# Activation table loads written by hand, each behind the last activation of the other table's group

## What was changed

`preload_act_table_set` emits one table load where it stands, whether any activation of that table follows or not. Five loads in the prologue, six in each of the 19 steps and three behind the barrier are written by hand; the compiler then adds none. In a step the six stand outside the conditions on the window, so they are in the steps 0, 1 and 16 to 18 too. The order of everything else is kept.

```diff
@@ -653,6 +653,9 @@
 
         def act_program(e):
             act = lambda out, i, f, **kw: e.activation(out=out, in_=i, func=f, **kw)
+            table = lambda name: e.preload_act_table_set(name)
+            SILU, EXPLN, SIGMOID, SQRT = ("silu_and_others", "natural_log_exp_and_others", "sigmoid_and_others",
+                                          "sqrt_and_others")
 
             def norm_stats(t):
                 e.wait_ge(S(f"x{t % 4}"), 16 * (t // 4 + 1))
@@ -791,6 +794,7 @@
                     gbank(("yt", n, c)).bitcast(BF16)[:, 0:512].rearrange("p (a b) -> p a b", b=128),
                     AF.Copy, scale=gnw[:, 0:1]).then_inc(gfree(("yt", n, c)), 1)
 
+            table(SILU)
             for t in range(NT):
                 norm_stats(t)
                 if t > 0:
@@ -799,12 +803,14 @@
                     tap3(t - 9)
                 if t >= 11:
                     silu(t - 11)
+            table(SIGMOID)
             norm_copy(NT - 1)
             tap3(7)
             f2 = lambda ap: ap.rearrange("p a b -> p (a b)")
             pbg = psum[:, LX, :].rearrange("p (c n) -> p c n", n=32)
             e.wait_ge(S("bg_done"), NT)
             act(beta[:], pbg[:, :, 0:16], AF.Sigmoid).then_inc(S("beta_done"), 1)
+            table(EXPLN)
             e.wait_ge(S("t1_done"), 1)
             act(ab, t1, AF.Abs).then_inc(S("ga"), 1)
             e.wait_ge(S("ga"), 1)
@@ -884,6 +894,8 @@
                     osquare(2 * w2 + 1, 0)
                 if 0 <= w1 < NW:
                     eexp(2 * w1 + 1, 1, 1)
+                table(SILU)
+                if 0 <= w1 < NW:
                     x_up(2 * w1, 2)
                 if 1 <= w1 < NW:
                     silu(8 * w1 + 7)
@@ -981,16 +997,19 @@
                     e.wait_ge(S("sc_free_d"), q - 1)
                 act(scrB[:, hb], pbank(sbk[q % 2][3]), AF.Silu).then_inc(S("sc_free_a"), 1)
 
+            table(SQRT)
             for t in range(NT):
                 out_stats(0, t)
                 mid_stats(t)
                 if t >= 2:
                     h2_copy(t - 2)
+            table(SILU)
             h2_copy(14)
             h2_copy(15)
             for j in range(16):
                 for nb in range(4):
                     sc_evict(j, nb)
+            table(SQRT)
             e.wait_ge(S("sc_y"), 64)
             for t in range(NT):
                 out_stats(1, t)
```

## What the kernel has to compute

```python
def rms_norm(x, w):
    y = xf * lax.rsqrt(jnp.mean(xf * xf, axis=-1, keepdims=True) + NORM_EPS)
    return y * w

def gated_deltanet_mixer(h, w_in, conv_w, a_log, dt_bias, norm_w, w_out):
    qkv, z, b_logit, a_logit = jnp.split(h @ w_in, ...)
    qkv = jax.nn.silu(causal_depthwise_conv(qkv, conv_w))
    q, k, v = jnp.split(qkv, [GDN_QK, 2 * GDN_QK], axis=-1)      # q, k are L2-normed
    beta = jax.nn.sigmoid(b_logit)
    g = -jnp.exp(a_log) * jax.nn.softplus(a_logit + dt_bias)
    o = chunked_gated_delta_rule(q, k, v, g, beta)               # exp of cumulated g, triangular solve,
    gate = jax.nn.silu(z)                                        # scan of the state over the chunks
    return (rms_norm(o, norm_w) * gate) @ w_out

def short_conv_mixer(h, w_in, conv_w, w_out):
    u, b_gate, c_gate, z = jnp.split(h @ w_in, 4, axis=-1)
    y = b_gate * causal_depthwise_conv(c_gate * u, conv_w)
    return (y * jax.nn.silu(z)) @ w_out

def reference(x, ...):
    for i in range(DEPTH):                                       # DEPTH = 2
        h = rms_norm(x, pre_norm_w[i])
        y = (gated_deltanet_mixer, short_conv_mixer)[i % 2](h, ...)
        x = x + rms_norm(y, post_norm_w[i])
    return x
```

## Where the time went without the edit

| what | value |
|---|---|
| time, median of 3 runs | 1703.58 us (1694.23 to 1703.67) |
| span of the profiled execution, slowest core | 1700.0 us |
| PE busy | 1522.8 us (90%) |
| ACT busy | 1008.2 us (59%) |
| PE, ACT busy from 250 to 700 us | 408.95 us, 416.28 us |
| delta rule steps | from about 87 to 985 us |

### Its profile

The page is one execution under the profiler, slowest core; times in us unless marked ns, Lnnn a source line. Parts: engine busy times, 40 slices in busy tenths (PEclk is TensorE's granted clock), DMA queues, the critical chain, the costliest instruction groups (busy, mean ns, idle before and its releaser), DMA issues.

```text
span 1700.0 us, 43338 instructions; the slowest of 8 cores (1685.6 to 1700.0 us)
## 1 busy us (share of the span) xinstructions
PE 1522.8 (90%) x13372; PEld 851.7 (50%) x13372; DVE 1048.9 (62%) x1657; ACT 1008.2 (59%) x2354; POOL 948.7 (56%) x1697
## 2 busy tenths in 40 slices
PE   2568899989999898899997789999999999999997
PEld 2335555556556555566555534444444444444443
DVE  2657888888888887888887525553444433444221
ACT  4758899899999899899998723441111111111211
POOL 5657877787777877777777422233433333333233
PEclk9889999999999999999999878889999999999999
DMA  8433100100000102100005054344432121211242
GB/s 197 92 51 51 27 3 3 27 3 2 3 2 3 27 3 33 21 3 2 3 4 94 8 137 125 124 124 85 82 58 50 26 51 26 51 25 26 87 156 104
DMA packets 33533, 84.74 MB, mean 50 GB/s; under 512 B 3872, under 2 KB 4128, under 8 KB 33312
## 3 DMA queue, kind: packets, MB, share of 16 engines
q0 software_dynamic: 20496, 37.82, 14.0%
q1 hardware_dynamic: 12816, 44.15, 8.0%
HBM read 103.00 MB, written 16.78 MB: 70 GB/s over the span
## 4 chain that ended last, share of the span: by engine, by line
PE 56%; ACT 16%; issue 12%; POOL 8%; DVE 5%; DMA 2%; POOLq 1%; ACTq 1%; DVEq 0%; SPq 0%
PE psum L219 54%; ACT L655 3%; ACT ex L655 3%; DVE cacc L1000 2%; ACT X L655 2%; PE psum L220 2%; ACT oj L655 1%; ACT yT L655 1%; ACT cacc L655 1%; DMA wn<-pre_norm_w 1%; ACT bv L655 1%; ACT vn L655 1%; POOL rk L1400 1%; POOL qd L1466 1%; POOL sq L1372 1%
## 5 line engine op out<-in xcount | busy, mean ns | idle before, releaser
L1000 DVE SCALAR_TENSOR_TENSOR cacc<-psum,gcw,cacc 128x512 f32<-128x512 f32 x384 | 283.8, 746 | 36.4 <-ACT cacc L655 25.8
L219 PE MATMUL psum<-yT,scwa 128*128 128x512 bf16 x1024 | 226.6, 384 | 1.5 <-ACT yT L967 1.5
L219 PE MATMUL psum<-yT,gw 128*128 128x512 bf16 x1024 | 222.3, 379 | 0.0
L655 ACT ACTIVATE scrB<-psum 128x512 f32<-128x512 f32 x64 | 38.2, 597 | 290.5 <-PE psum L219 290.5
L219 PE MATMUL psum<-hT,yT 128*128 128x512 bf16 x768 | 198.5, 405 | 4.5 <-POOLq L170 2.6
L1000 DVE SCALAR_TENSOR_TENSOR U<-psum,E_l,U 128x512 bf16<-128x512 f32 x192 | 143.2, 746 | 37.5 <-PE psum L219 36.3
L219 PEld LDWEIGHTS psum<-yT,scwa 128*128 128x128 bf16 x1024 | 101.2, 99 | 125.0 <-issue 14.9
L1001 DVE TENSOR_TENSOR sc_cu<-psum,scrA 128x512 f32<-128x512 f32 x64 | 44.3, 693 | 191.0 <-PE psum L219 188.0
L219 PEld LDWEIGHTS psum<-yT,gw 128*128 128x128 bf16 x1024 | 100.0, 98 | 121.0
L1001 DVE TENSOR_TENSOR Mb<-psum,mask 128x512 bf16<-128x512 f32 x192 | 131.8, 687 | 34.8 <-PE psum L219 34.5
L1000 DVE SCALAR_TENSOR_TENSOR sc_t<-sc_cu,sc_cw,sc_t 128x512 f32<-128x512 f32 x128 | 96.2, 751 | 72.8 <-POOL sc_t L1670 66.2
(11 more groups left out here) (167 smaller groups left out, 3550.8 us busy)
## 6 DMA issues: line engine op xcount, KB each, us to landing
xs<-x SPq DMA_DIRECT2D x16, 512.0 KB, 4.4
scwa<-w_sc POOLq DMA_DIRECT2D x32, 256.0 KB, 6.6
mid<-xs SPq DMA_DIRECT2D x16, 512.0 KB, 5.2
xs<-mid SPq DMA_DIRECT2D x16, 512.0 KB, 3.3
gw<-w_sc POOLq DMA_DIRECT2D x32, 256.0 KB, 6.6
out<-xs SPq DMA_DIRECT2D x16, 512.0 KB, 2.6
AQ<-x SPq DMA_DIRECT2D x8, 512.0 KB, 5.8
yT<-x SPq DMA_DIRECT2D x8, 512.0 KB, 6.0
```

What stands on the lines that cost most here:

```text
L219: mm = lambda out, l, r, start=True, stop=True: e.matmul(out, lhsT=l, rhs=r, start=start, stop=stop)
L655: act = lambda out, i, f, **kw: e.activation(out=out, in_=i, func=f, **kw)
L1000: stt = lambda o, a, s, b, op0, op1: e.scalar_tensor_tensor(out=o, in0=a, scalar=s, in1=b, op0=op0, op1=op1)
```

## On the chip

New time over old: 1.0426, so slower.

The changed kernel took 1793.76 us (median of 5 runs, 1768.44 to 1908.84) against 1703.67 us for the kernel before beside it. The ratio is 1.0426, with a 95% interval from 1.0375 to 1.0478: slower by about 73 us, where 1720 us was forecast.

What follows compares the result with a forecast made beforehand. TensorE and ScalarE were taken to bound the delta rule steps together, TensorE alone behind the barrier. 1703.6 + 14.5 (edges) + 5 (steps) - 3 (prologue) = 1720 us, range 1705 to 1737.

Steps and rivals of the forecast that it cites:

- +5 us on all the full steps together: Full delta rule steps: activations between a load's new and old place come 1.28 us later, part returning as waits; +5 us.
- idle time ahead of the loads: ScalarE's idle time before loads is small, at most about 0.8 us a step, 11.2 us for all 103 loads.
- The chain over vn and the state: Steps: the vn copy stands behind a load; the state copy hanging on it already waits 1.65 us; within the +5 us.
- the 19 extra loads: Nearly all in the steps at the two ends, 122 loads against 103; together +14.5 us.
- 7 at the start: Step 0: the statistics of window 0 stand behind six loads, 7.7 us, delaying TensorE; about 7 us.
- 7.5 at the end: Six loads after step 18's copy before the barrier, about 6 us, and two more in step 17, perhaps 1.5 us.
- the prologue's earlier loads: Prologue: loads moved ahead of their waits give back about 3 us.
- The extra loads in the steps ahead of that: Step 17: two more loads ahead of the last square cost perhaps 1.5 us.
- The price of a load: Each table load on ScalarE takes 1.28 us; six in a row take 7.7 us.

## Afterwards

### Why the prediction was wrong

**The main cause.** The changed kernel is slower because in every full step of the delta rule a table load of 1.28 us now runs ahead of activations whose results TensorE is about to need, where before it ran behind them, in time in which TensorE had work. Such activations are the copies of X (the running result of the triangular inverse), of vn (the new values of the scan) and of the state. In eleven full steps on one core TensorE's waits for ScalarE's copies of X rose from 3.2 to 37.7 us and those for vn from none to 19.9 us; most waits of other kinds fell, and the eleven steps grew by 44.9 us, 4.1 a step. The number of loads in them is the same. With the loads written by hand but back at their activations the kernel took 1.002 times the time before, and with them early but the 19 superfluous ones left out 1.034 times, of 1.043 for the full change.

**What the prediction said of the steps, and where it failed.** It put +5 us on all the full steps together; over the 15 steps from the first window's copy into rowsT to the last one's they lost 57.4 us. This is the term that was mis-sized, by more than ten times. It rested on two readings. One was right: there was hardly any idle time ahead of the loads to be filled (11.2 us for all 103), so little was to be won. The other was the error: of the activations between a load's new and old place, which all come 1.28 us later, it priced one only, the vn copy, and that one only by way of the state that hangs on it. It did not ask for each of them how soon TensorE needs the result, and the copies of X, behind four of the six loads, it did not price at all. Nor would the sum of the waits have told it: 3.2 us of waits for X in eleven steps says that X comes in time, not by how much. The start times of the two engines say that. In the kernel before, vn was written from 759.19 to 759.80 us, with the load on ScalarE from 759.82 on, and TensorE's first matmul with vn began at 760.05, right behind its matmul before and without a wait. That quarter of a microsecond was no slack: in the changed kernel, where TensorE stood waiting for vn, the matmul began 0.25 us behind the end of the copy as well. So the slack was none, and a load of 1.28 us ahead of vn made TensorE wait for 1.43 us. At the other such vn copy of a step mostly 0.80 us lay between copy and matmul, and the wait that came was 0.58 us.

**The chain over vn and the state.** The prediction named it: a later vn makes the state later, for which ScalarE already waited. It holds in kind, as ScalarE's waits for the state rose from 8.8 to 17.1 us in the eleven steps. But it was taken as the only one. With just the two loads at the vn copies early, the eleven steps grew by 12.8 us; with just the four others early, by 28.5 us, and there TensorE waited for X. Exchanging one single load with one copy of X in each step cost 0.75 us a step on the core that the traces here are read on and 0.91 on the median of the eight, and 0.77% of the time (0.57 to 0.97).

**Any result that TensorE is waiting for counts.** With the loads early but behind the copies of X and vn, the kernel still took 1.0127 times the time before, and TensorE waited 15.3 us for the copy of the state that stood behind a load instead. Put behind that copy as well, the loads still cost about half a per cent. These last 9.7 us in the eleven steps are not settled; TensorE's waits for U from VectorE rose from 5.0 to 10.1 us with them, and VectorE's for the convolution taps of ScalarE from 17.7 to 26.5 us.

**The edges.** The prediction had the 19 extra loads at 14.5 us, 7 at the start and 7.5 at the end, and the prologue's earlier loads at 3 us in return. The mechanism was right at both ends. At the start six loads in a row took 7.72 us ahead of the first window's statistics; with the extra loads left out, ScalarE's copy of that window's decay rows (rowsT) came 8.9 us earlier (7.8 on the median of the cores). At the end six more stood between ScalarE's last copy, over at 1054.50 us, and the barrier, and TensorE resumed at 1062.51 after 8.80 us of idle time in place of 2.65, 6.15 us more where 6 was forecast. The extra loads in the steps ahead of that, put at 1.5 us, cost 5.5: from the last window's copy into rowsT to the first matmul behind the barrier it took 91.2 us with all the extra loads and 79.6 without, 11.6 us. So the two ends made 20.5 us on this core, and the ratio fell from 1.043 to 1.034, about 14 us, which the two intervals leave uncertain by some 9 us. The prologue gave back 1.85 us of the 3 on the core read here, 1.6 on the median core.

**The price of a load.** The 1283 ns of a load in the kernel before held for loads by hand, also in a row (7.72 us for six). The Trainium skill, in "ScalarE: Activation LUTs", section "What ACT_TABLE_LOAD costs", gives the load about 1283 ns, with which the traces agree (a mean of 1283 ns over 103 loads before and 122 after), and adds a drain of about 1380 ns to every switch. Here the measurement differs and decides: in the kernel before, from the end of the vn copy at 759.80 us to the start of the exponential at 761.11 us there are 1.31 us, load included. The same page of the Trainium skill, section "Step-by-step: what each stage is for", says that the compiler places the load right before the activation that needs it. The trace of the kernel before agrees: the load above stands directly ahead of the exponential. In the steps of this kernel that was the better place, as the ratios 1.002 and 1.034 show.

### What to carry to other kernels

On an engine that runs in order, moving a fixed cost ahead means moving everything between its new and its old place back; ask for each instruction in between who needs its result and when, and read the slack from start times, less the time that the handing over takes where the other engine does wait (0.25 us for vn here), not from the sum of waits. A load at the last moment, right behind a copy that another engine is waiting for, hides behind what that engine does with the copy; here it paid to move loads forward only in the prologue, where some of them could run in ScalarE's waits (1.85 us). And a load written into a loop outside its conditions is paid in the steps that do nothing, where the pipeline is at its emptiest.

### What the hardware showed that was not expected

Where TensorE waited for the copy of vn, its matmul began 0.24 to 0.26 us behind the end of the copy in 18 of 20 cases; a gap of that size between two engines, with no wait shown, is already the last moment. Seven loads in a row took 9.15 us and six took 7.72 us, 1.29 to 1.31 us each, the barrier lying between the sixth and the seventh: no part of a load was seen to overlap with the next. In one and the same execution of the changed kernel core 0 passed from the barrier to the end in 701.3 us at a granted TensorE clock of 0.99 of full speed, and core 6 in 730.4 us at 0.95, while they were within a microsecond of each other at the barrier; a comparison of the slowest cores alone would have put that difference on the change.
